# Weights laid out by load unit and by partition in device memory, in a three-block transformer kernel

## The diff under test

The host stores nine weight arrays in another order before the launch. Eight dense arrays are stored unit by unit, and within a unit partition by partition, so that the 8 x 512 values that a partition receives are one run of 16 KB (8 KB for a half), where they were eight runs of 2 KB. The experts' down is stored so that a partition's 4 x 1024 values are one run of 16 KB, where they were four runs of 4 KB. Gate and up were already runs of 16 KB. `w_in1`, `w_q_b` and `w_kv_b` stay as they were. What lands in SBUF, its order and every wait are the same.

```diff
+UNITS_OF = dict(ada0="ada_w0", ada1="ada_w1", mod2="w_mod_2", win0="w_in0", wout0="w_out0", wout1="w_out1", win2="w_in_2",
+                wout2="w_out_2")
+
+def by_units(w, every_8th):
+    w = w.reshape(-1, w.shape[-1])
+    n = w.shape[1] // W
+    if every_8th:
+        return w.reshape(P, -1, n, W).transpose(2, 0, 1, 3)
+    return w.reshape(-1, P, n, W).transpose(2, 1, 0, 3)
+
+def by_partitions(w):
+    return w.reshape(EXPERTS, FT, P, D).transpose(0, 2, 1, 3)
+
+def laid_out(name, w):
+    if name == "w_exp_down_2":
+        return by_partitions(w)
+    if name in UNITS_OF.values():
+        return by_units(w, name in ("ada_w0", "ada_w1", "w_mod_2"))
+    return w
...
         def source(kind, u):
-            if kind in ("ada0", "ada1"):
-                w = a["ada_w0" if kind == "ada0" else "ada_w1"]
-                return w[:, u * W:(u + 1) * W].rearrange("(p k) n -> p k n", p=P)
...
+            if kind in UNITS_OF:
+                return a[UNITS_OF[kind]][u]
...
-        wd_d = a["w_exp_down_2"][0]
+        wd_d = a["w_exp_down_2"].rearrange("e p k n -> e (p k) n")
...
-                    src = w[bass.ds(e, 1), :, :].rearrange(("o (p k) n -> p (o k) n", "o (k p) n -> p (o k) n")[j == 2], p=P)
+                    src = w[bass.ds(e, 1), :, :].rearrange("o (p k) n -> p (o k) n", p=P)
...
-                sp.dma_start(dst, w[p].rearrange(("(p k) n -> p k n", "(k p) n -> p k n")[j == 2], p=P)).then_inc(e_in[p][j], 16)
+                sp.dma_start(dst, w[p].rearrange("(p k) n -> p k n", p=P)).then_inc(e_in[p][j], 16)
...
-    given = {name: np.ascontiguousarray(inputs[name]) for name in _INS}
+    given = {name: np.ascontiguousarray(laid_out(name, np.asarray(inputs[name]))) for name in _INS}
```

More of the change, by code:

```diff
@@ L367, in source @@
                 return a["w_kv_b"].rearrange("(k p) n -> p k n", p=P)
-            w = a[{"win0": "w_in0", "wout0": "w_out0", "wout1": "w_out1"}[kind]]
-            return w[:, u * W:(u + 1) * W].rearrange("(k p) n -> p k n", p=P)
+            raise ValueError(kind)
         def unit_parts(n):
```

## What the kernel has to compute

```python
mod = silu(c) @ ada_w + ada_b                 # ada_w 1024 x 3072, for each of two blocks
h = rmsnorm(x) * (1 + scale) + shift
o = attention(h @ w_in0) ; x = x + gate * (o @ w_out0)          # w_in0 1024 x 4096
o = latent_attention(h @ w_in1) ; x = x + gate * (o @ w_out1)
mod = silu(c_2) @ w_mod + b_mod                # 1024 x 6144
mix = concat(dilated_attention(h @ w_in_2), conv(h @ w_in_2)) @ w_out_2
x = x + gt1 * mix
# 32 experts, two for each token; every expert's weights are read
y = (silu(xb @ w_gate[e]) * (xb @ w_up[e])) @ w_down[e]   # 1024x512, 1024x512, 512x1024
out = rmsnorm(x + gt2 * weighted_sum(y))
```

## The kernel as it stood

| | before |
|---|---|
| median time of three runs | 1624.59 us |
| profiled execution's own time | 1623.84 us |
| its span | 1622.1 us |
| TensorE busy | 1425.9 us, 88% |
| VectorE busy | 659.0 us, 41% |
| data moved | 338.15 MB in 100716 packets, 92057 of them under 8 KB |
| queue of SyncE's loads | 83040 packets, 307.24 MB, 49.4% of the engines' time |
| chain of waits, by engine | PE 66%, DMA 16%, DVE 12% |
| granted TensorE clock, mean | 0.951 |

### Its profile

How to read it: one execution, slowest core, us unless ns; L and a number is a source line. 1 busy time by engine, 2 the same in 40 slices (tenths; PEclk the granted TensorE clock), 3 DMA queues, 4 the chain that set the end, 5 groups by cost and what they waited for, 6 DMA issues and landing times.

```text
span 1622.1 us, 17193 instructions
## 1 busy us (share of the span) xinstructions
PE 1425.9 (88%) x6530; PEld 723.6 (45%) x6530; DVE 659.0 (41%) x1202; ACT 357.2 (22%) x778; POOL 111.1 (7%) x228
## 2 busy tenths in 40 slices
PE   4999999889998999999899989969997968869684
PEld 2444443555454544674554456433443323334241
DVE  5765101985257523331479954152211111111126
ACT  2443101662220053440410055010000000000001
POOL 3000000010100000000300000022000000000012
PEclk9999999999999999999999989979998989989897
DMA  9762323400157534002233221348999999999994
GB/s 343 276 214 88 104 104 119 108 1 1 43 211 236 185 114 146 1 1 104 102 132 105 103 104 71 137 169 289 411 415 410 417 413 416 413 415 422 416 406 174
DMA packets 100716, 338.15 MB, mean 208 GB/s; under 512 B 13629, under 2 KB 19566, under 8 KB 92057
## 3 DMA queue, kind: packets, MB, share of 16 engines
q1 hardware_dynamic: 83040, 307.24, 49.4%
q0 software_dynamic: 5744, 13.74, 2.8%
q10 hardware_dynamic: 11848, 16.04, 2.8%
HBM read 323.65 MB, written 17.24 MB: 210 GB/s over the span
## 4 chain that ended last, share of the span: by engine, by line
PE 66%; DMA 16%; DVE 12%; ACT 2%; issue 2%; SPq 1%; POOL 0%; DVEq 0%; ACTq 0%; POOLq 0%
PE bank L681 15%; DMA slots<-in_w_exp_up 12%; PE score_banks L673 11%; PE score_banks L1063 10%; PE score_banks L681 9%; DVE bufD L2120 5%; PE bank L1073 4%; PE bank L657 4%; PE bank L916 2%; PE score_banks L851 2%; PE score_banks L909 2%; DMA slots<-in_ada_w 2%; PE bank L855 2%; DVE bufD L1781 1%; DMA slots<-in_w_mod 1%
## 5 line engine op out<-in xcount | busy, mean ns | idle before, releaser
L681 PE MATMUL bank<-slots 128*128 128x512 f32 x608 | 265.1, 594 | 4.3 <-ACTq L1273 2.5
L673 PE MATMUL score_banks<-slots 128*128 128x512 f32 (+1 forms) x584 | 244.9, 578 | 8.8 <-ACTq L1199 6.1
L1063 PE MATMUL score_banks<-slots,norm_row 128*64 128x512 f32 (+1 forms) x768 | 168.9, 607 | 40.5 <-DMA slots<-in_w_exp_up 39.1
L681 PEld LDWEIGHTS bank<-slots 128*128 128x128 f32 x608 | 114.0, 190 | 146.2 <-issue 142.9
L673 PEld LDWEIGHTS score_banks<-slots 128*128 128x128 f32 x584 | 112.1, 194 | 134.6 <-issue 127.8
L681 PE MATMUL score_banks<-slots 128*128 128x512 f32 (+1 forms) x384 | 157.0, 568 | 0.6 <-PE bank L681 0.3
L2220 DVE TENSOR_TENSOR mix<-probsT,score_banks 128x256 f32<-128x256 f32 (+1 forms) x39 | 14.4, 369 | 298.4 <-ACT probsT L1468 298.2
L1073 PE MATMUL bank<-slots,mix 128*64 128x512 f32 (+1 forms) x864 | 116.9, 486 | 11.5 <-issue 9.8
L1063 PEld LDWEIGHTS score_banks<-slots,norm_row 128*64 128x64 f32 (+1 forms) x768 | 59.8, 142 | 144.1 <-issue 143.3
L681 PEld LDWEIGHTS score_banks<-slots 128*128 128x128 f32 x384 | 72.9, 197 | 79.0 <-issue 79.0
L1468 ACT ACTIVATE probsT<-score_banks 128x256 f32<-128x256 f32 (+1 forms) x39 | 13.4, 342 | 421.2 <-PE score_banks L1063 421.2
(11 more groups left out here) (319 smaller groups left out, 1527.7 us busy)
## 6 DMA issues: line engine op xcount, KB each, us to landing
slots<-in_w_exp_down SPq DMA_DIRECT2D x32, 2048.0 KB, 35.1
slots<-in_w_exp_gate SPq DMA_DIRECT2D x32, 2048.0 KB, 30.0
slots<-in_w_exp_up SPq DMA_DIRECT2D x32, 2048.0 KB, 31.6
slots<-in_w_in SPq DMA_DIRECT2D x16, 2048.0 KB, 9.3
slots<-in_w_mod SPq DMA_DIRECT2D x24, 1024.0 KB, 5.2
slots<-in_ada_w SPq DMA_DIRECT2D x18, 1024.0 KB, 7.3
slots<-in_w_out SPq DMA_DIRECT2D x6, 2048.0 KB, 7.9
slots<-in_ada_w SPq DMA_DIRECT2D x3, 2048.0 KB, 20.2
```

Source lines behind the costliest of these rows:

```text
L673: last = mm(bank[:, cols], w[:, k, lo:lo + P], src[:, k, cols], start=(k == 0), stop=(k == kts - 1))
L681: last = mm(bank[:, 0:cols], src[:, k, t * P:(t + 1) * P], rhs(k), start=(k == 0), stop=(k == kts - 1))
L1063: last = mm(out, rows[:, k, :], e_gu[it.p][:, :, k, c * pc.ff:(c + 1) * pc.ff], start=(k == 0), stop=(k == KT - 1))
```

## Timing with the edit

Change in run time: +0.77%.

| | before | after |
|---|---|---|
| median | 1623.63 us (1622.59 to 1624.67, 5 runs) | 1638.57 us (1630.45 to 1639.36, 5 runs) |
| profiled execution's own time | 1623.84 us | 1630.45 us |
| its span | 1622.1 us | 1628.8 us |
| packets | 100716 | 52587 |
| share of the engines' time of SyncE's queue | 49.4% | 47.9% |

The ratio of after to before is 1.0077, with a 95% interval of 1.0061 to 1.0092: the change made the kernel slower. In a later job the median was 1640.71 us against 1624.91 us (ratio 1.0111, 1.0088 to 1.0134). The after trace shown is of the shortest of the first five executions.

A forecast was written before the change was run, and what follows sets the result against it. Loads were taken to set the end only at the experts and in the first 27 us, with some w_mod halves in the chain. Savings of about 4, 1 and 1 us gave 1624.6 - 6 = 1618.5 us, range 1609 to 1627 us.

The forecast's parts named there:

- 4 at the experts: From 1168 to 1545 us, with full DMA engines: down in 16 KB runs saves 1.0%, about 4 us of the 377.
- 1 at the start: First 27 us, waiting for the modulation weights at 391 GB/s: saves some 6% of at most 25 us, about 1 us.
- 1 in the halves of w_mod: Dense stages: some halves stand in the chain at about 5 us each; they save 0.1 to 0.3 us each, 1 us together.
- The rival: Start: 16 KB packets push x and tables back 5 to 10 us; without experts' gain, about 1629 us; chance of slower 0.13.
- a fixed cost of 6.4 ns for a packet: DMA loads: each packet costs some 6.4 ns plus 77.4 ns for each 2 KB, so fewer packets save time.
- hidden: Dense stages: TensorE and VectorE set the pace, so dense loads other than the w_mod halves save nothing.

## Review

### Why the prediction was wrong

The prediction was 1618.5 us, a gain of 6 us (4 at the experts, 1 at the start, 1 in the halves of w_mod); the kernel took 1638.57 us, 15 us more than before.

- The main cause: the DMA engines take turns between the queues, one packet (one contiguous run) each. With the first modulation weights (`ada_w0`) in runs of 16 KB (8 KB for a half) on SyncE's queue, c, x, the constants and the small tables on ScalarE's queue got one short packet for each of these. From 4 to 12 us the trace has 206 packets of 16 KB beside 207 of 32 bytes. The last table landed at 36.6 us where it had been 19.3 us, and the first dense product started at 60.7 us where it had been 45.1 us.
- What shows that cause: with `ada_w0` alone back in runs of 2 KB the product started at 45.4 us and the kernel took 1616.8 us, 7 us less than the kernel before in the same job. In the changed kernel c's two loads, each of 8 packets of 32 bytes for each engine, landed some 5.0 us apart (0.85 + 8.3 us and 1.3 + 12.8 us), which is 8 turns of a 16 KB packet at 26.3 GB/s for an engine (0.62 us). When x too was stored in runs of 16 KB it took 9.8 us behind c, for 8 turns of 1.24 us. When all but the first of SyncE's loads were issued behind x, x landed at 32.5 us and not 32.6 us. With all layouts new and SyncE's second and later loads held until the tables had landed, the product started at 47.8 us and the kernel took 16 us less than the changed one (1624.51 against 1640.71 us).
- The Trainium skill's page "DMA: Bandwidth & Descriptors", section "Queues, rings and completion order", says that an engine goes round robin between its queues at packet granularity, where a packet is typically some 9 to 17 descriptors. The trace agrees with the round robin, with c's 10.6 us where it was 2.8 us. On the size of a turn the measurement decides: 8 short packets of c took 8 turns, and a whole run of 16 KB went in one.
- The step that failed: "The start saves some 6% of at most 25 us, about 1 us." It took the wait for the modulation weights in the chain to be the only limit of the start, and looked at the rate alone. The rate did rise, by 8% (from 391 to 421 GB/s). But beside the weights stood x and the tables, on the same engines and with under 2 us to spare: the last table came 17.3 us later and the first dense product 15.5 us. TensorE's first instruction waited for the last table in the kernel before already, at 19.27 us. So the start did not save 1 us but lost 15.5 us.
- The rival, that packets of 16 KB would push x and the tables back, was named with the right mechanism and priced too low: 5 to 10 us, where the delay of x was 17.5 us and that of the last table 17.3 us. Its time of 1629 us had only the lower end of these 5 to 10 us in it. A count gives the delay. Each engine had 16 packets of c and 32 of x on ScalarE's queue, 48 turns. On SyncE's queue it had 48 packets too: 24 of 16 KB, 16 of 8 KB and 8 of 16 KB, 10.5 MB for all engines. So x ended when SyncE's queue ran dry, and the tables landed just behind (the engines' busy share fell from 1.01 up to 32 us to 0.55 from 32 to 36 us). With 2.7 MB of ScalarE's queue it is 13.2 MB, which at 421 GB/s are 31 us.
- The gain at the experts was right in kind and close in size: 4 us and 419 GB/s were expected from a fixed cost of 6.4 ns for a packet. With down alone in the new layout the kernel took 5.0 us less (1618.97 against 1623.95 us), at 420 GB/s. The packets' own recorded times (medians of 84, 159, 309 and 611 ns for 2, 4, 8 and 16 KB) fit some 9 ns for each packet and 75 ns for each 2 KB. For an expert that is 1833 ns where it was 1858 ns, 1.3%, or 5 us of the 377.
- The other dense weights were called hidden, with 1 us for the halves of w_mod. In the traces one such wait went from 5.76 to 5.16 us, and the two others changed by 0.1 us, one down and one up; with w_mod in its old layout and down alone changed the first of these took 5.50 us. The kernel with all of them but `ada_w0` changed was 2.2 us faster than the one with down alone, which the intervals do not tell from nothing.
- A loss that the prediction did not have at all is at the handover from the router to the experts. In one of two profiled executions of the changed kernel a gather of 64 rows was issued at the same time as two weight loads of 2 MB, took 9.4 us and not 2.8 us, and left the span 6 us longer. Gate and up were in runs of 16 KB before the change too; what differs is that the gather had been issued 3.0 us ahead of them and is now 1.4 us ahead or 0.1 us behind. The scatters ahead of it share the engines with a load of down. From the last scatter's issue to the read of the table it took 5.4 us with down in runs of 4 KB, and 6.1 to 7.9 us in seven traces with down in runs of 16 KB, 6.2 us where nothing else was changed. That the layout of down is the reason thus rests on one trace with the old layout.
- What stays open: 15.5 us lost at the start less 5 us gained at the experts are 10.5 us. The profiled execution was 7 us over the kernel before and the median 15 us. In the profiled execution 3.9 us of the lag were regained ahead of the experts, up to 865 us; the kernel with down alone changed gained 2.8 us on the kernel before from 435 to 575 us, so most of that is not from the new dense layouts. That the late gather makes up the difference is not shown, as the other executions have no trace. The mean granted clock on record was 0.952 in the two executions of the changed kernel at 1630 and 1632 us and 0.948 to 0.950 in the three at 1639 us; whether that is a cause or a companion is not shown either. With SyncE's loads held at the start a spread of 12 us remained, from 1618.87 to 1631.17 us.

### What to carry to other kernels

Before the runs of a load are made longer, look at what small transfers share the engines with it: each of their packets waits for one run of the other queue, so count their packets per engine and multiply by the time of that run, as long as the other queue has work. Where they stand ahead of the first product or at a handover, keep the neighbour's runs short there, or let the large loads wait until the small ones have landed: that one wait was worth 16 us here. The gain of going from 4 to 16 KB is small, 1.3% of a stretch in which the engines are full, so take it where no small transfer that another engine waits for shares the engines.

### What the runs showed of the hardware that was not expected

- Loads of 4 KB took 10.6 us to land beside loads in 16 KB runs and 2.8 us beside loads in 2 KB runs (medians of two), at full engines in both cases.
- The turns go by number of packets and not by bytes. In the kernel before, with 2 KB runs on SyncE's queue, the engines moved 390 packets of 2 KB and 403 of x's 4 KB from 7 to 13 us; in the changed kernel 83 packets of 16 KB and 87 of 4 KB from 14 to 18 us. A turn of both queues cost x some 0.24 us there (0.084 + 0.159 us by the packets' recorded times) and some 0.77 us here (0.611 + 0.159 us).
- x landed no earlier for being issued earlier: 32.54 us against 32.64 us.
- Full engines moved 391 GB/s in runs of 2 and 4 KB, 415 GB/s with a third in 4 KB runs, and 420 to 421 GB/s where SyncE's runs were of 16 KB (with halves of 8 KB at the start).
- A gather of 64 rows issued beside two loads of 2 MB took 9.4 us, where it took 2.8 us when it was issued 1.4 us ahead of them.
